# A decoder step on one core: the order of work where sparse attention meets its output projection

**Trace summary.** How to read it: one execution, slowest core, us unless ns; L and a number is a source line. 1 busy time by engine, 2 the same in 40 slices (tenths; PEclk the granted TensorE clock), 3 DMA queues, 4 the chain that set the end, 5 groups by cost and what they waited for, 6 DMA issues and landing times. The chain is left out here.

```text
span 1657.5 us, 34579 instructions
## 1 busy us (share of the span) xinstructions
PE 1552.8 (94%) x13797; PEld 1404.9 (85%) x13797; DVE 1123.2 (68%) x2274; ACT 779.4 (47%) x1646; POOL 228.4 (14%) x323
## 2 busy tenths in 40 slices
PE   5898999999999999989999899889899999999997
PEld 3887868899999999989999555545799999999996
DVE  5899957785757758674362677666368686775866
ACT  4554666552534525443224655545245344452544
POOL 2016350000000110102001444334000000000000
PEclk9999999999999999999999999888999999999999
DMA  9989864234537454534233400110231332323321
GB/s 323 294 285 308 270 175 130 64 118 135 152 107 224 140 142 126 129 91 115 58 78 107 120 27 2 52 34 20 77 101 53 88 104 65 102 84 95 103 77 58
DMA packets 237948, 200.11 MB, mean 121 GB/s; under 512 B 8082, under 2 KB 196834, under 8 KB 237520
## 3 DMA queue, kind: packets, MB, share of 16 engines
q1 hardware_dynamic: 230768, 174.61, 35.3%
q0 software_dynamic: 6720, 23.23, 4.9%
q10 hardware_dynamic: 304, 0.10, 0.0%
HBM read 188.87 MB, written 11.20 MB: 121 GB/s over the span
## 5 line engine op out<-in xcount | busy, mean ns | idle before, releaser
L894 ACT ACTIVATE wh<-raw 128x1024 fp32r<-128x1024 f32 (+2 forms) x129 | 118.6, 922 | 276.4 <-PE ps L2308 250.1
L2635 PE MATMUL ps<-Hh,bh 128*128 128x288 f32 x608 | 180.1, 296 | 1.4 <-DVE t L1974 1.4
L2635 PE MATMUL ps<-Hh,bl 128*128 128x288 f32 x608 | 179.0, 294 | 0.0
L2635 PE MATMUL ps<-Hl,bh 128*128 128x288 f32 x608 | 179.0, 294 | 0.0
L2308 PE MATMUL ps<-Hh,wh 128*128 128x288 f32 (+1 forms) x688 | 152.9, 304 | 4.2 <-ACT u_s L1072 2.0
L1501 DVE TENSOR_TENSOR wl<-raw,wh 128x1024 fp32r<-128x1024 f32 (+2 forms) x129 | 135.2, 1049 | 19.8 <-ACT wh L894 19.5
L2308 PE MATMUL ps<-Hl,wh 128*128 128x288 f32 (+1 forms) x688 | 148.7, 298 | 0.0
L2308 PE MATMUL ps<-Hh,wl 128*128 128x288 f32 (+1 forms) x688 | 148.7, 298 | 0.0
L2308 PE MATMUL ps<-ah,wh 128*128 128x288 f32 x656 | 141.0, 297 | 1.5 <-issue 1.5
L2308 PE MATMUL ps<-al,wh 128*128 128x288 f32 x656 | 140.5, 296 | 0.0
L2308 PE MATMUL ps<-ah,wl 128*128 128x288 f32 x656 | 140.4, 296 | 0.0
(11 more groups left out here) (391 smaller groups left out, 3909.2 us busy)
## 6 DMA issues: line engine op xcount, KB each, us to landing
ada<-in_w_ada_dram SPq DMA_DIRECT2D x64, 1024.0 KB, 8.5
raw<-in_ffn_w_up_dram SPq DMA_DIRECT2D x88, 512.0 KB, 4.8
raw<-in_conv_w_pw_dram SPq DMA_DIRECT2D x24, 512.0 KB, 9.1
raw<-in_ffn_w_down_dram SPq DMA_DIRECT2D x32, 384.0 KB, 3.9
raw<-in_ffn_w_down_dram SPq DMA_DIRECT2D x32, 320.0 KB, 3.2
raw<-in_w_kv_dram SPq DMA_DIRECT2D x12, 512.0 KB, 4.0
out_win_sample_dram<-in_state_win_dram POOLq DMA_DIRECT2D x8, 512.0 KB, 3.8
C<-in_cache_kv_dram POOLq DMA_DIRECT2D x32, 128.0 KB, 4.1
```

The lines of the kernel that those rows point to most:

```text
L894: A(wh[:, u % RING, 0:K, 0:w], raw[:, u % RING, 0:K, 0:w], ACT.Copy).then_inc(hi_ready, 1)
L2635: last = M(ps[:, bank, 0:HT], wt[:, blk, k], rt, start=(j in (0, 1, 2, 6) and k == 0 and i == 0), stop=(k == 3 and i == 2), skip_group_che ...
```

**Old kernel.**

| | us |
|---|---|
| Time, median of 3 runs | 1661.87 (1656.02 to 1665.7) |
| Profiled execution: time, span | 1659.15, 1657.5 |
| TensorE busy | 1552.8 (94% of the span) |
| VectorE, ScalarE, GpSimd busy | 1123.2, 779.4, 228.4 |
| TensorE busy from 1154 to 1174 us | 19.15 of 20.00 |
| TensorE busy from 1174 to 1179 us | 0.21 of 5.00 |
| TensorE's waits for `wl` from 1155 to 1240 us | 5.8 in two, the longest 4.9 |
| Mean granted TensorE clock, whole span | 0.979 |

**Task.**

```python
o_c = einsum(p_c, vc)      # compressed blocks
o_s = einsum(p_s, vs)      # selected blocks
o_w = einsum(p_w, vw)      # sliding window
g = sigmoid(gate)
o = g[..., 0:1] * o_c + g[..., 1:2] * o_s + g[..., 2:3] * o_w
y = o.reshape(B, T, 1024) @ w_o
x = x + m[:, 2][:, None, :] * y
x = x + m[:, 5][:, None, :] * swiglu(modulate(x, ...), w_up, w_down)
```

**Patch.** The last sample sequence's steps are dealt out twice as densely in its step of the list, so that they lie in the first half of it. The four buffers `PT` rotate over the prompt turns alone, no longer over all turns. The first split of the projection moves to the last product of the second-last prompt item, ahead of that item's output; the second and third move behind the last output. The projection begins with one tile in place of three.

```diff
--- before.py
+++ after.py
@@ -239,7 +239,7 @@
                 smp += [("s_keys", b, 0), ("s_keys", b, 1), ("s_score", b, 0), ("s_weigh", b, 0)]
         rest, n_old, n_smp = [], 0, 0
         while n_old < len(old) or n_smp < len(smp):
-            if n_smp < len(smp) and (n_smp * max(len(old), 1) < n_old * len(smp) or n_old == len(old)):
+            if n_smp < len(smp) and (n_smp * max(len(old), 1) < n_old * len(smp) * (2 if j == SMP_BACK[-1] else 1) or n_old == len(old)):
                 rest.append(smp[n_smp])
                 n_smp += 1
             else:
@@ -256,6 +256,7 @@
 SLOT = {m: k for k, m in enumerate(m for m in ATT if m[0] in ("score", "cmp", "s_score"))}
 TURN = {m: k for k, m in enumerate(m for m in ATT if m[0] in
                                    ("turn", "s_turn", "s_oturn", "s_keys", "s_gates", "p_gates", "vc"))}
+PBUF = {m: k % 4 for k, m in enumerate(m for m in ATT if m[0] == "turn")}
 PROD = {m: k for k, m in enumerate(m for m in ATT if m[0] == "prod")}
 ORD = {it: k for k, it in enumerate(ITEMS)}
 assert TURN[("s_gates", 0, 0)] % 2 == 0 and TURN[("p_gates", 0, 0)] % 2 == 1
@@ -263,13 +264,13 @@
 
 def freed(m):
 
-    same = [k for k in TURN if k[0] == "turn" and TURN[k] < TURN[m] and TURN[k] % 4 == TURN[m] % 4]
+    same = [k for k in PBUF if TURN[k] < TURN[m] and PBUF[k] == PBUF[m]]
     return PROD[("prod",) + same[-1][1:]] + 1 if same else 0
 
 
 SPLIT_WO = ATT.index(("s_oturn", NB - 1, 0))
 N_LAST = len(PROMPTS) - 1
-WO_AT = {ATT.index(("prod", N_LAST, 0)): 0, ATT.index(("prod", N_LAST, 1)): 1, ATT.index(("out", len(ITEMS) - 1, 0)): 2}
+WO_AT = {ATT.index(("prod", N_LAST - 1, len(_blocks(N_LAST - 1)) - 1)): (0,), ATT.index(("out", len(ITEMS) - 1, 0)): (1, 2)}
 assert min(WO_AT) > SPLIT_WO
 
 
@@ -1423,7 +1424,7 @@
                     if freed(m):
                         act.wait_ge(S("pv"), freed(m))
                     K = NCP if x_ == 0 else P
-                    A(PT[j % 4][0:K], src[0:K], ACT.Copy).then_inc(S("pt_act"), 1)
+                    A(PT[PBUF[m]][0:K], src[0:K], ACT.Copy).then_inc(S("pt_act"), 1)
                 elif what == "p_gates":
                     A(gates[:].rearrange("p i h r -> p i (h r)"),
                       src[:, 0:4 * 48].rearrange("p (i f) -> p i f", i=4), ACT.Copy).then_inc(S("pt_act"), 1)
@@ -1475,7 +1476,8 @@
                     smp_done(act)
                     A(Oh[:, :, TP:T], oTs[:], ACT.Copy).then_inc(S("os_hi"), 1)
                 if at_ in WO_AT:
-                    split_hi(U_WO + WO_AT[at_])
+                    for m_ in WO_AT[at_]:
+                        split_hi(U_WO + m_)
             for m in range(DC - 2):
                 split_hi(U_WO + m + SPLIT_AHEAD)
                 square(2, m)
@@ -2206,7 +2208,7 @@
                     if freed(m):
                         dve.wait_ge(S("pv"), freed(m))
                     K = NCP if x_ == 0 else P
-                    V.tensor_copy(PT[j % 4][0:K], src[0:K]).then_inc(S("pt_dve"), 1)
+                    V.tensor_copy(PT[PBUF[m]][0:K], src[0:K]).then_inc(S("pt_dve"), 1)
                 elif what == "s_gates":
                     tm = t2[:, 1, 0:3 * TS].rearrange("p (f t) -> p f t", t=NT)
                     V.tensor_tensor(tm, src[:, 0:3 * TS].rearrange("p (f t) -> p f t", t=NT),
@@ -2265,7 +2267,8 @@
                     dve.wait_ge(S("os_hi"), 1)
                     V.tensor_tensor(Ol[:, :, TP:T], oTs[:], Oh[:, :, TP:T].bitcast(F32), ALU.subtract).then_inc(S("os_lo"), 1)
                 if at_ in WO_AT:
-                    split_lo(U_WO + WO_AT[at_])
+                    for m_ in WO_AT[at_]:
+                        split_lo(U_WO + m_)
             dve.wait_ge(x_upd, DC * (len(CH) + 1))
             for m in range(DC - 2):
                 residual(len(CH) + 1, m, U_WO + m)
@@ -2805,7 +2808,7 @@
                 K = P if br < 2 else NCP
                 for par in range(2):
                     last = M(ps[64 * par:64 * par + 64, 6 + it % 2, 0:2 * P], v,
-                             PT[TURN[("turn", n, x_)] % 4][0:K].rearrange("p (g q) -> p g q", g=G)[:, par::2, :],
+                             PT[PBUF[("turn", n, x_)]][0:K].rearrange("p (g q) -> p g q", g=G)[:, par::2, :],
                              start=(x_ == 0), stop=(x_ == len(steps) - 1))
                 last.then_inc(S("pv"), 1)
 
@@ -2933,7 +2936,7 @@
 
             pe.wait_ge(S("os_lo"), 1)
             pe.wait_ge(S("o_free"), len(ITEMS))
-            updated(U_WO, Oh, Ol, 2, None, RING)
+            updated(U_WO, Oh, Ol, 2, None, 1)
             ffn(1)
 
             def turn_final(tb, cc):
```

**Effect.** New time over old: 0.9958, so close to no change.

The changed kernel takes 1654.5 us (median of 20 runs, 1644.19 to 1660.55) against 1659.5 us for the kernel before (20 runs beside it, 1651.04 to 1667.48). The ratio of the two is 0.9958, with a 95% interval of 0.994 to 0.9976: 7.0 us of 1659.5, from 4.0 to 10.0. The two medians are 5.0 us apart, inside that interval.

What follows compares the result with a forecast made beforehand. It took TensorE's 4.91 us standstill before the projection, and its waits for ScalarE's evacuations, as the limits to shorten. Gains of 1.8 + 0.9 + 0.8 + 2 = 5.5 us from 1661.87 us gave 1656.5 us, range 1649 to 1663.

Steps and rivals of the forecast that it cites:

- The rotation: Attention stage: PT buffers rotating over prompt turns alone take waits for older products out of the evacuations; 2 us gained.
- The start of the projection: Seam between attention and output projection: two splits move behind the last output, so TensorE starts at 1177.0, gaining 1.8 us.
- The short wait after the three tiles: Early in the projection: TensorE's 0.9 us wait goes, since the fourth split then has two tiles of slack.
- The half clock: Half-speed stretch behind the gap ahead of the projection: it costs 1.4 us, and a shorter gap returns 0.8 us.
- The sum at the seam: Between attention and projection: earlier start 1.8 us, short wait gone 0.9 us and half-speed time returned 0.8 us.
- The way to the other side: ScalarE's first split holds the last evacuations, so the projection starts no earlier; lower attention clock adds 4 us, giving 1666 us.

**Why the prediction held, and which of its terms did not.**

**The main cause.** The kernel became faster because the four buffers for turned scores rotate over the prompt turns alone. With that part of the change alone, it took 0.9949 of the time before (interval 0.9929 to 0.9969), and 4.8 us less (± 1.0) once all runs are brought to the same mean granted clock, at 9.8 us for each 0.01 ("at equal clock" below); the whole change gave 5.2 us less (± 0.9). The forecast was 1656.5 us, a fall of 5.4 us or 0.3% from 1661.87, a median of three runs. Measured were 1654.5 us against a median of 1659.5 over 20 runs, and a ratio of 0.9958, a fall of 0.42%. The total came out near from other terms than the sum had: the rotation's was too small by 2.8 us, those of the seam together too large by 2.4 us in the traces. That they nearly cancelled was luck.

**The rotation, counted as 2 us: 4.8 measured.** The mechanism was named rightly: evacuations waited for older products to free their buffer. I read its size from TensorE's own waits for ScalarE's evacuations, 3.7 and 3.2 us, and counted 2 us of the 6.9. The 3.7 us in three vanished whole, the 3.2 us stayed. The 3.7 us were three waits of 1.24 us, one each at the end of the second, seventh and ninth prompt item. They came about by a detour: an evacuation that stood for a product held what came after it on its own engine. VectorE idled 2.95 us ahead of one, with a sample's scores behind it; ScalarE weighted those later and evacuated the item's last turn later, and TensorE waited for that. These three items, each with two evacuations held in this way, became 1.37, 1.5 and 1.49 us shorter at full clock, a little more than TensorE's direct waits. With the new rotation in these three alone the kernel was 3.4 us faster (± 1.0) at equal clock, with it in all others alone not faster at all (+0.6 ± 1.0). The two together are 1.9 us (± 1.7) short of the whole rotation, and where that sits stays open. The Trainium skill, page "Perfetto Trace Analysis", section "Optimization Strategy", says that a gap which repeats can mean that there isn't enough memory for the next tile, by buffer count or tile size; this trace agrees in part. The gap did repeat (three waits of 1.24 us) and was one of buffers, but four buffers were enough as soon as they were handed out in the order in which they are read.

**The start of the projection, counted as 1.8 us: 0.9 measured.** From the start of the last compressed scores of attention, a mark that both kernels have, it took 17.75 us before and 16.84 us after. The forecast had the last products end a microsecond and a half later, since ScalarE's first split would hold the evacuations behind it; it was 3.0 us (12.83 us behind those scores before, 15.86 after). ScalarE sat 4.13 us on the load. The load of the projection's weights was issued 1.64 us sooner (forecast: 1.4), but the split began only 0.8 us sooner, since from issue to split it took 5.97 us in place of 5.12; why, the runs don't show. With the split moved behind the last turn, the wait of 3.05 us was gone, the projection started 14.39 us behind the scores, and the kernel was 3.5 us (± 1.3) faster again at equal clock, 3.9 us (± 1.4) under the one with the new rotation alone. So the seam had the 3.5 us that it promised, and the place of one split took them back.

**The short wait after the three tiles, counted as 0.9 us: gone, as forecast.** With one tile at the start TensorE has no wait for a low part left in the projection; with three tiles put back it has two (4.9 us together), and the kernel is 2.2 us (± 1.3) slower at equal clock.

**The half clock, of which 0.8 us was to come back: it cost about 1 us more.** This step failed in its sign. I took the gap right ahead of the projection as what sets the half-speed stretch, and the gap shrank from 4.91 to 0.98 us. But the clock fell at about 1172.2 us, ahead of that gap: TensorE had been idle for 3.05 us shortly before, and it was busy for only 3.49 of the last 7.60 us ahead of the projection. The stretch at 1.2 GHz after the start grew from 3.1 to about 5.3 us. With pairs of matmuls 0.48 us apart there and 0.27 us apart at full clock, the 2.2 us more cost about 1 us. This ate the 0.9 us above, so that the projection up to its last pair of weight tiles took 40.8 us as against 41.0. In the kernel with the later split TensorE was busy for 6.09 of the last 8.10 us, the clock stayed at 2.4 GHz, and the same part took 38.4 us. That the idle time of the whole stretch decides, and not a single gap, fits these three traces; it was not tested by itself. The Trainium skill, page "TensorE: Matmul & The Clock Gate", section "What's actually happening", has the array at 1.2 GHz after idleness and at 2.4 GHz once it is busy, and by how busy it has lately been; the traces of the seam agree, with matmul pairs 0.48 us apart at the low level and 0.27 us at the high one, but a stretch of attention does not: with the new rotation alone the clock was at the low level from 1048 to 1062 us, though TensorE was busy for all of these 14.00 us; there the measurement stands.

**The sum at the seam** was 3.5 us (1.8, 0.9 and 0.8) and came to 1.1 us in the traces (58.8 to 57.7 us, from the last compressed scores to the projection's last pair of weight tiles), and to nothing that the times can show: the whole change against the rotation alone is 0.4 us (± 1.2) at equal clock.

**The way to the other side** had ScalarE's first split hold the last evacuations so long that the projection starts no earlier, with 4 us more from a lower clock in attention. Its first half came true in part (0.9 us earlier, not 1.8); the second did not over the runs (mean clock 0.9756 after, 0.9751 before), though single executions of the attention stage differ by more than that.

**What stays open.** The ratio gives 7.0 us (4.0 to 10.0) and the equal clock 5.2; whether fewer waits also keep the clock up, or that is chance, these runs don't tell. The move of the last sample sequence to the front under the old rotation was not tried. By the order of the steps it can't run: the evacuation of the second-last prompt item's fifth turn would wait for a product that stands behind the turn of the sample's output, and this turn waits for that evacuation. So the new rotation is also what makes the sample's move possible, though the move itself is worth nothing that the times show: without it the changed kernel is as fast (0.1 ± 1.2 us).

**What to carry to other kernels.**

Rotate a ring of buffers over the things that use it, not over a counter that others advance too; and look for evacuations whose releaser is a consumer of an older tile, since the engine that idles there also delays what stands behind it, and the busiest engine's waits show that only later and under another name. On an engine that works in order, put a step that waits for a transfer behind all short work that others wait for, even if the transfer is then used a little later. Before counting on a shorter gap for the clock, look at the idle time of the whole stretch ahead of it: here 4.91 us of idleness cut into 3.05 and 0.98 cost more half-speed time after the start (5.3 us) than the one gap had (3.1 us).

**What was not expected of the hardware.**

The 210 matmuls of one prompt item (the ninth, from the output of the item before to its own) came in the same order of work but for the buffers, and took 19.37 us at a granted clock of 1.00 in one execution (the new rotation in three items) and 26.36 us at 0.63 in another (the new rotation in all): 7 us apart, more than the whole effect under study. What TensorE did ahead of the fall does not tell the two apart. In the slower execution the clock fell at about 1042 us, and TensorE had been busy for 2.45 of the 4.00 us before; in the faster one it was busy for 2.45 of the same 4.00 us, 1043.19 to 1047.19, and for 12.51 of the last 14.20 us in both, and the clock stayed. In the slower one it then stayed low for some 20 us, though TensorE was busy for 18.93 of the 20.00 us from 1042 on. What sets it stays open. Two executions of attention can thus be equal in length (212.86 us in the kernel before, 212.85 us with the new rotation alone) though one has 4.4 us less of waiting at full clock. Steps at full clock, on the other hand, repeat to 0.02 us from one execution to the next, and carry more than the totals.
